# Attention, routing and expert loop of a decoder step, rebuilt: paired half-height score matmuls, x1 kept on chip, tokens placed by matmul

### What is the reference?

```python
s = einsum('...hgd,...hkd->...hgk', q, k) * HEAD_DIM ** -0.5      # 8 heads, 2 kv heads, 64 wide
p = masked_softmax(s, mask)                                       # selected blocks; window of 512 + self
o = g_cmp * o_cmp + g_slc * o_slc + g_win * o_win
x1 = layer_norm(ALPHA * x + concat(y_ssd, o) @ w_out)             # 1,032 tokens x 1,024
scores = sigmoid(x1 @ router_w)                                   # 64 experts, 4 of 8 groups, top 6
slot_tok = full((cap,), n).at[dest].set(tok_sorted)               # blocks of 128 slots, one expert each
slot_w = zeros((cap,)).at[dest].set(w_sorted)
for i in range(n_blocks):
    acc = acc.at[slot_tok[i]].add(swiglu(x1[slot_tok[i]], w_e[block_e[i]]) * slot_w[i])
y = layer_norm(ALPHA * x1 + acc + swiglu(x1, shared))
```

### What does the change do?

In attention the queries are stored already scaled by -1/8, and a score matmul takes 64 rows of them directly, the two heads of a pair one after the other; GpSimd copies no queries. One VectorE instruction adds the mask to the negated scores, writes them to SBUF and takes their minimum; ScalarE takes the exponential in SBUF. Copies of turned probabilities are split between ScalarE (first 512 columns) and VectorE (the rest). All loops of this step are written out.

In routing, x1 and its transposes of all nine tiles stay in SBUF, the layer norm takes one VectorE pass less, and the shared expert moves out of the loop. Slots are filled by matmuls of one-hot rows that VectorE writes (slot within block against block, times token or weight), and the shared expert runs between them; the scatter to DRAM is gone. Loops are written out.

In the experts' loop the pairs of blocks come in groups of eight, and a group without blocks is skipped by one branch. In the final norm GpSimd and VectorE take all statistics first and gain and bias after that. The clearing of semaphores moves from ahead of the experts to ahead of routing.

```diff
...
-                nc.scalar.copy(k.qrT[:, :, at], pT[:, 1, :].rearrange("p (c r) -> p c r", r=P)[:, :, 0:R])
+                turned = pT[:, 1, :].rearrange("p (c r) -> p c r", r=P)[:, :, 0:R]
+                if R == P:
+                    nc.scalar.activation(k.qrT[:, :, at], turned, ACT.Copy, scale=-SCALE)
...
-                    nc.gpsimd.tensor_tensor(qst[gr][rows, :],
-                                            k.qrT[rows, bass.ds(c, 1), t * P:(t + 1) * P].rearrange("p a n -> p (a n)"),
-                                            scale[rows, :], ALU.mult)
...
+            def scores(s, low, high):
+                t, c, br = pairs[s]
                 k0, n = first_key(t, br), keys(t, br)
-                for i in range(0, n, 512):
+                for i in range(low, min(n, high), 512):
                     w = min(512, n - i)
-                    mm = nc.tensor.matmul(pS[j % 2][:, i // 512, 0:w], qst[gr][:], K[br][:, k0 + i:k0 + i + w],
-                                          start=True, stop=True)
-                mm.then_inc(s_done, 1)
-
-            def scores_staged(t, c, j):
-                if j == 0:
-                    pe.wait_ge(staged, c + (t * 4 + 1))
-                pe.wait_ge(exp_free, c * 4 + (t * 16 + j + 1))
-                scores(t, c, j)
-
-            def turn(t, c, j):
-                br, gr = branch(j)
-                pe.wait_ge(exp_done, c * 4 + (t * 16 + j + 1))
-
-                pe.wait_ge(pt_copied, c * 4 + (t * 16 + j + 1))
-                for i in range(keys(t, br) // P):
-                    mm = nc.tensor.transpose(pT[:, i // 4, (i % 4) * P:(i % 4 + 1) * P], Pr[j % 2][:, i * P:(i + 1) * P],
+                    for gr in range(2):
+                        if i == 0 and s:
+                            pe.wait_ge(masked[gr], s)
+                        rows = slice(gr * 64, gr * 64 + 64)
+                        mm = nc.tensor.matmul(pS[gr][:, i // 512, 0:w], k.qrT[rows, c, t * P:(t + 1) * P],
+                                              K[br][rows, k0 + i:k0 + i + w], start=True, stop=True)
+                        if i + w == n:
+                            mm.then_inc(scored[gr], 1)
...
+            for s in range(NP_ + 2):
+                if s < NP_:
+                    scores(s, 0, 512)
+                if 1 <= s <= NP_:
+                    turn(s - 1, 0)
+                if s >= 2:
+                    values(s - 2, 1)
+                if s < NP_:
+                    scores(s, 512, SEQ)
+                if 1 <= s <= NP_:
+                    turn(s - 1, 1)
+                    values(s - 1, 0)
...
-                nc.vector.tensor_tensor(S[:, n - P:n], S[:, n - P:n], diag[:], ALU.add)
-                if br == 1 and t >= WIN_T:
-                    nc.vector.tensor_tensor(S[:, 0:P], S[:, 0:P], oldest[:], ALU.add)
-                v.drain()
-                nc.vector.tensor_reduce(nm[:, j:j + 1], S[:, 0:n], AX.X, ALU.max, negate=True).then_inc(max_ready, 1)
...
+                mask = mask_win[:, 0:WK] if br and n == WK else mask_sel[:, SEQ - n:SEQ]
+                v.wait_ge(scored[gr], s + 1)
+                if s >= 2:
+                    v.wait_ge(turned_[gr], s - 1)
+                nc.vector.tensor_tensor_reduce(Sm[s % 2][gr][:, 0:n], pS[gr][:].rearrange("p a b -> p (a b)")[:, 0:n], mask,
+                                               1.0, -NEG, ALU.add, ALU.min, nm[:, at:at + 1])
+                v.drain().then_inc(masked[gr], 1)
...
+                    nc.vector.tensor_copy(PT[gr][:, 4:n // P].rearrange("p a b -> p (a b)"), pT[:, 1, 0:n - 512]
+                                          ).then_inc(copied_b[gr], 1)
...
+                nc.scalar.activation(Sm[s % 2][gr][:, 0:n], Sm[s % 2][gr][:, 0:n], ACT.Exp, bias=nm[:, at:at + 1], scale=-1.0,
+                                     accum_out=L[:, at:at + 1])
...
-                    g.indirect_dma_start(d["slot_rows"], bass.IndirectOffsetOnAxis(dest[0:R, t, c:c + 1], 0),
-                                         choice[0:R, t, c], None).then_inc(scattered, 16)
...
+            def place(t):
+                R = rows_of[t]
+                pe.wait_ge(choices_ready, t + 1)
+                for c in range(TOPK):
+                    mm = nc.tensor.matmul(pG[:, 0:2 * NBLK], at_slot[t % 2][0:R, c],
+                                          in_block[t % 2][0:R, c].rearrange("p a n -> p (a n)"),
+                                          start=(t == 0 and c == 0), stop=(t == NT and c == TOPK - 1))
+                mm.then_inc(placed, 1)
...
+            for a in range(NT + 3):
+                if a <= NT:
+                    turn_mix(a)
+                if a == 2:
                     pe.wait_ge(consts, 16 * 13)
-                    pe.wait_ge(x1T_ready, t + 2)
-                    for c in range(DC):
-                        mm = nc.tensor.matmul(pG[0:Rx], xT[:, c, 0:Rx], sgu[:, c], start=(c == 0), stop=(c == DC - 1))
-                    mm.then_inc(gu_done, 1)
-                    for c in range(DC):
-                        mm = nc.tensor.matmul(pR[0:Rx], xT[:, c, 0:Rx], wr[:, c], start=(c == 0), stop=(c == DC - 1))
-                    mm.then_inc(router_done, 1)
-
-            pipeline(pe, step)
+                if a >= 2:
+                    router(a - 2)
+                if a == NT + 1:
+                    gate_up(0)
+                if a <= NT:
+                    project_mix(a)
+                if 1 <= a <= NT + 1:
+                    turn_x1(a - 1)
+                if a == NT + 1:
+                    gate_up(1)
...
+            gate_up(2)
+            turn_h(0)
+            gate_up(3)
+            down(0)
             pe.wait_ge(dv, 2)
+            pe.wait_ge(scores_ready, NT + 1)
             nc.tensor.transpose(pR[0:1], be[:], k.ident[:]).then_inc(pp, 1)
-            pe.wait_ge(slots_loaded, 16)
-            for a in range(2):
-                mm = nc.tensor.transpose(pG[:, a * P:a * P + NBLK], slots[:, :, a], k.ident[0:NBLK, 0:NBLK])
-            mm.then_inc(pp, 1)
+            turn_h(1)
+            gate_up(4)
+            down(1)
+            turn_h(2)
+            gate_up(5)
+            down(2)
+            place(0)
+            turn_h(3)
+            gate_up(6)
+            place(1)
+            place(2)
...
+                nc.vector.scalar_tensor_tensor(out=x, in0=x, scalar=mv[0:R, 0:1], in1=gain[0:R, :], op0=ALU.subtract, op1=ALU.mult)
+                v.drain()
                 v.wait_ge(rstd_ready, t + 1)
-                nc.vector.tensor_scalar(xs[0:R, :], xs[0:R, :], mv[0:R, 0:1], rstd[0:R, 1:2], ALU.subtract, ALU.mult)
-                v.drain()
-                nc.vector.tensor_tensor(xs[0:R, :], xs[0:R, :], gain[0:R, :], ALU.mult)
-                v.drain()
-                nc.vector.tensor_tensor(xs[0:R, :], xs[0:R, :], bias[0:R, :], ALU.add)
+                nc.vector.scalar_tensor_tensor(out=x, in0=x, scalar=rstd[0:R, 1:2], in1=bias[0:R, :], op0=ALU.mult, op1=ALU.add)
...
+            for a in range(NT + 3):
+                if a >= 2:
+                    choose(a - 2, rows_of[a - 2])
+                if a <= NT:
+                    norm(a, rows_of[a])
             v.drain().then_inc(dv, 1)
+            product(0)
+            product(1)
...
+            for t, R in enumerate(rows_of):
+                if t >= 2:
+                    v.wait_ge(placed, t - 1)
+                for c in range(TOPK):
+                    nc.vector.tensor_scalar(at_slot[t % 2][0:R, c], io128[0:R], slotf[0:R, t, c:c + 1], None, ALU.is_equal)
+                    for a, value in enumerate((tokf[0:R, t:t + 1], chosen_w[0:R, t, c:c + 1])):
+                        last = nc.vector.tensor_scalar(in_block[t % 2][0:R, c, a], io128[0:R, 0:NBLK], blkf[0:R, t, c:c + 1],
+                                                       value, ALU.is_equal, ALU.mult)
+                last.then_inc(choices_ready, 1)
+                if t in (1, 4, 6, 8):
+                    n = (1, 4, 6, 8).index(t)
+                    product(n + 5)
+                    add_shared(n + 2)
...
+            for t in range(6, NT + 1):
+                add_shared(t)
...
+        def pairs_of_blocks(eng, nb, body):
+            body(0, True)
+            with eng.Fori(1, GROUP) as i:
+                body(i, False)
+            with eng.Fori(1, NBLK // 2 // GROUP) as group:
+                with eng.If(nb > group * (2 * GROUP)):
+                    with eng.Fori(0, GROUP) as j:
+                        body(group * GROUP + j, False)
...
-            inv_std(0, P)
             for t, R in enumerate(rows):
-                if t < NT:
-                    inv_std(t + 1, rows[t + 1])
+                inv_std(t, R)
+            for t, R in enumerate(rows):
                 add_bias(t, R)
...
-            for t in range(NT + 3):
+            for t in range(NT + 2):
                 if t <= NT:
                     stats_of(t, rows[t])
-                if 1 <= t <= NT + 1:
+                if t >= 1:
```

(233 more changed lines are left out.)

361 lines of the change are left out of this document (148 added, 213 removed).

### What did one profiled run look like?

One profiled execution on the slowest core, in us unless ns is written; L12 is line 12 of the kernel. 1 busy time (PEld: TensorE's weight loads), 2 busy tenths in 40 slices (PEclk: granted clock), 3 DMA queues, 4 the chain that ended last, 5 costly groups with the idle time before them and its releaser, 6 DMA issues. The chain is left out here.

```text
span 2864.4 us, 39048 instructions
## 1 busy us (share of the span) xinstructions
PE 2216.0 (77%) x11359; PEld 1644.9 (57%) x11359; DVE 978.0 (34%) x2216; ACT 426.4 (15%) x881; POOL 523.9 (18%) x753
## 2 busy tenths in 40 slices
PE   7999975527999578998222599940999999999970
PEld 4766745407999456776122344410777777777750
DVE  3344416650000344443388256570111111111113
ACT  1111110000000144444000001000111111111111
POOL 0000001002331143222122000025122222222213
PEclk9999976656999589999566699975999999999995
DMA  6011022018884200000413311101899999999973
GB/s 229 29 48 42 24 76 56 29 43 236 284 285 153 89 8 8 4 4 4 188 62 125 113 63 69 52 11 56 315 356 358 351 353 360 358 346 354 358 227 133
DMA packets 167995, 448.21 MB, mean 156 GB/s; under 512 B 32972, under 2 KB 103541, under 8 KB 141337
## 3 DMA queue, kind: packets, MB, share of 16 engines
q1 hardware_dynamic: 108176, 327.50, 30.3%
q0 software_dynamic: 27744, 94.12, 12.4%
q10 hardware_dynamic: 32000, 25.70, 2.9%
HBM read 391.84 MB, written 69.95 MB: 161 GB/s over the span
## 5 line engine op out<-in xcount | busy, mean ns | idle before, releaser
L888 PE MATMUL ph<-pages,weight_room 128*128 128x128 f32 (+1 forms) x2176 | 260.0, 284 | 22.2 <-DMA pages<-o_kv_cmp_prompt 22.2
L888 PEld LDWEIGHTS ph<-pages,weight_room 128*128 128x128 f32 x2176 | 258.4, 201 | 23.3 <-issue 22.8
L2196 PE MATMUL e_pG<-e_gate,e_xT 128*128 128x256 f32 x1072 | 244.9, 382 | 1.3 <-ACT e_xT L2233 0.8
L2196 PE MATMUL e_pG<-e_up,e_xT 128*128 128x256 f32 x1072 | 242.3, 379 | 0.0
L2210 PE MATMUL e_pY<-e_down,e_hT 128*128 128x512 f32 x536 | 241.2, 593 | 0.5 <-ACT e_hT L2250 0.5
L2196 PEld LDWEIGHTS e_pG<-e_up,e_xT 128*128 128x128 f32 x1072 | 203.7, 190 | 27.7
L2196 PEld LDWEIGHTS e_pG<-e_gate,e_xT 128*128 128x128 f32 x1072 | 200.5, 192 | 26.7 <-ACT e_xT L2233 1.2
L2148 POOL DMA_INDIRECT s_acc<-e_y,add_rows x67 | 106.4, 1589 | 572.2 <-ACT e_y L2267 566.6
L2276 DVE TENSOR_TENSOR e_h<-e_silu,e_pG 128x256 f32<-128x256 f32 x67 | 28.2, 421 | 435.5 <-ACT e_silu L2246 435.5
L2210 PEld LDWEIGHTS e_pY<-e_down,e_hT 128*128 128x128 f32 x536 | 96.8, 190 | 96.9 <-issue 96.8
L1166 PE MATMUL att_pO<-v_rows,probsT 128*128 128x128 f32 x1056 | 143.8, 282 | 0.0
(11 more groups left out here) (456 smaller groups left out, 2992.7 us busy)
## 6 DMA issues: line engine op xcount, KB each, us to landing
e_gate<-i_exp_gate SPq DMA_DIRECT2D x67, 1024.0 KB, 6.8
e_up<-i_exp_up SPq DMA_DIRECT2D x67, 1024.0 KB, 8.8
e_down<-i_exp_down SPq DMA_DIRECT2D x67, 1024.0 KB, 7.8
pages<-i_cache_kv_cmp ACTq DMA_DIRECT2D x192, 128.0 KB, 6.4
pages<-i_cache_kv_cmp SPq DMA_DIRECT2D x192, 128.0 KB, 5.5
pages<-i_cache_kv_cmp POOLq DMA_DIRECT2D x128, 128.0 KB, 5.2
w_in_sb<-i_w_in SPq DMA_DIRECT2D x3, 2048.0 KB, 15.9
weight_room<-i_x SPq DMA_DIRECT2D x8, 512.0 KB
```

Source lines behind the costliest of these rows:

```text
L888: mm = nc.tensor.matmul(ph[h][:, kv * P:kv * P + n], w1[:, kv, c], moving(c, kv), start=(c == 0), stop=(c == EC - 1))
L2196: mm = nc.tensor.matmul(pG[u][:, at:at + FE], xT[u][:, c], w[u][:, c], start=(c == 0), stop=(c == DC - 1))
```

### How fast was the old version?

| what | value |
|---|---|
| median of three runs | 2868.99 us (2868.76 to 2873.95) |
| the profiled execution's own time / its span | 2866.09 us / 2864.4 us |
| mean granted clock of TensorE | 0.87 |
| TensorE busy in the span | 2216.0 us (77%) |
| VectorE, ScalarE, GpSimd busy | 978.0, 426.4, 523.9 us |
| bytes read / written in HBM | 391.84 / 69.95 MB |

### What happened to the run time?

Faster: a run takes 4.9% less time than it did.

The changed kernel took 2729.86 us (2727.5 to 2730.56), against 2868.88 us for the kernel before: a ratio of 0.951, 95% interval 0.9494 to 0.9527, or 139 us less. The profiled span is 2728.4 us. The first fence is the busy time by window after: window, length, each engine (instructions), clock, DMA share, GB/s. The first row answers to the earlier trace rows, the second is routing.

The account below looks back on a forecast made before the run. The prediction took the kernel as a chain of steps, with the prompt's attention bound by TensorE, busy 322 of 383 us. Savings of 80 + 68 + 16 + 3 = 167 us take 2869 to about 2702 us, range 2640 to 2775.

Parts of the forecast that it names:

- the stated range: Whole kernel: 2640 to 2775 us around 2702 us; faster 0.95, same 0.01, slower 0.04.
- the largest term: Attention of the prompt: 80 us saved, of the 167 us forecast in all.
- Attention: 80 us forecast: Attention of the prompt: half-height score pairs side by side, and part of TensorE's 61 us of waiting closed; 80 us.
- The step that failed: Attention's score matmuls: two of 64 rows run side by side in about half the time, saving 59 of some 119 us.
- The forecast's other term: Attention: merged mask and minimum, split copies and lost staging close part of TensorE's 61 us of waiting; put at 21 us.
- Routing: 68 us forecast: Routing: tile from 29.45 to about 18 us frees about 100 us over nine tiles; net 68 us.
- the shared expert would be covered there: Behind routing's loop: the shared expert covers what was 74.36 us of scatter waiting; one-hot writing and placing take some.
- Empty blocks: 16 us forecast: Experts' loop behind the last block: six empty pairs of blocks left of 22, saving about 16 us.
- Final norm: 3 us less forecast: Final norm: perhaps 3 us saved.
- The feared end, 2945 us: Attention: a pair's work runs in series, 8.5 us for each of 64 pairs; attention 545 us, kernel about 2945; slower 0.04.

### Why was the prediction right in routing and wrong in attention?

The kernel went from 2868.88 to 2729.86 us, 139 us less. 167 us were forecast; the time lies inside the stated range, but the largest term had the wrong cause.

**Main cause.** Two steps carry it. With the old routing alone put back the kernel takes 2798.0 us, so the new routing is worth 68 us. With the old attention of the prompt alone put back it takes 2790.3 us, so the new attention is worth about 60 us. The skipped empty blocks give 14 us, as read from the trace.

**Attention: 80 us forecast, about 59 measured, and the reason was wrong.** The step that failed was that score matmuls of 64 rows, two side by side, would save 59 us, half of their column time. They do run side by side: two heads of 512 columns take 1.06 us from start to next start, against 1.72 us on 128 rows. But with 128 rows in every score matmul, and nothing else changed (the heads of a pair are then summed, so only the time counts), attention takes 319.2 us instead of 329.3 and the kernel 2719.4 us. So the halving gained nothing. It need not have cost 10 us either: 7 of them lie in the first 12 of the step's 64 pairs, where the changed kernel had TensorE's lower clock of 1.2 GHz for some 30 us and the one with 128 rows kept 2.4 GHz. In the other 52 pairs, at 2.4 GHz in both, half height takes 293.0 us and full height 289.8.

As far as the runs show, two things take the saving. The scores wait for the score tiles of the pair before, mostly the second head's, which VectorE has not yet masked. With the first scores of a pair put behind older work that wait is gone, and the scores take 74.1 us from start to next start instead of 119.5; but the transposes then wait 41 us for ScalarE's copies and exponentials, and attention gets only 9 us shorter. And behind half-height scores the other matmuls take longer: over the 52 pairs the transposes and values take 59.9 + 125.3 = 185.2 us, behind full-height ones 55.2 + 119.2 = 174.4 us. The Trainium skill, TensorEngine Tiling (Array Packing), Key Properties, says that different tiles work in parallel and that a change of the tiling mode drains TensorE. The trace agrees with the first by the 1.06 us; the second fits these 10.8 us and the 0.205 us from a value matmul to a half-height score matmul, which is 0.112 us to a full-height one, but no row shows a drain as such.

The forecast's other term, that a merged mask, split copies and dropped query copies would close part of the 61 us in which TensorE waited, was put at 21 us; its merged mask alone brought up to 24. The old attention step, rebuilt part by part, took 388.7 us as it was, 380.2 us with its loops written out, 356.0 us with mask and maximum in one VectorE pass that writes to SBUF, and 344.1 us with ScalarE's copies ahead of its exponentials; the changed step takes 329.3 us. Of 59 us, taken in this order, 24 are the merged pass with the earlier release of the score tile (up to 5 of them a longer time at the higher clock), 12 the order on ScalarE, 8.5 the loops, and 15 the rest together. The forecast's sum had neither the order on ScalarE nor the loops. Before, TensorE's transposes waited 41.5 us for copies and 8.8 us for exponentials; after, 1.0 us for copies. What bounded the old step was the chain from score to probabilities to their turned copy, not the matmul columns, although TensorE was shown busy for 322 of 383 us: these first three changes won 45 us and left every matmul as it was. That the step gained 59 us in all, just what was put on the half height alone, is luck. The score matmuls' part of the step, from start to next start, did fall by 59 us, from 178.7 to 119.5; but with 128 rows it is 124.3, so what went was waiting between them.

**Routing: 68 us forecast, 68 measured.** A tile was forecast at about 18 us and takes 17.85, against 29.45; gate and up, down and the turning of the hidden rows, which left the loop, had taken 7.03 + 3.60 + 0.41 us of it. From the first load to the sums behind the loop the step takes 193.6 us instead of 290.0; from there to the experts' first weights 120.1 us instead of 96.0. So 96 us are won in the loop and 24 given back behind it. The forecast said that the shared expert would be covered there. For the most part it is: with seven eighths of its gate and up matmuls left out, about 55 us of TensorE's work by the 7.03 us that one tile's take, routing got only 10 us shorter. Behind the sums TensorE then waited 29 us for VectorE (14.4 us of it for one-hot rows), where it had waited 6 us, and its granted clock there was 0.84 instead of 0.95; how much of the lost gain each explains was not tried.

**Empty blocks: 16 us forecast, 14 measured.** GpSimd's idle time behind the last block fell from 25.66 to 11.75 us. No run put the old loop back alone; this is read from the trace.

**Final norm: 3 us less forecast, 2 us more measured.** It went from 54.0 to 56.2 us. The gains on VectorE and the biases on GpSimd now all come behind the last statistics, and together take from 2696.4 to 2726.2 us. Before, where they took turns, a gain took 1.22 us and a bias 2.34 us; now, side by side, they take 3.36 and 3.32 us at the median. Nine of each would take 32 us one after the other and now take 29.8 us, so running them at the same time gained next to nothing. The forecast's 3 us came without a working, and this wasn't tried by itself.

**The feared end, 2945 us,** assumed that a pair's work would run in series. The wait for the masks exists, 27.8 us of weight loads, but with the turning and values of the pairs before in between, a pair takes 5.1 us (329.3 us over 64 pairs) and not the 8.5 us that were feared.

### What carries over to other kernels?

A busy share of 84% doesn't make an engine the bound: read what its next instruction waited for, group by group, and price a change to the matmuls only where no such wait stands behind them. A pass taken out of a softmax chain, and the order of copies and exponentials on one engine, were worth more here than halving the matmul time. Work moved behind a loop is free only up to the engine that is already busy there, and leaving that work out in a trial shows which waits appear. Before a few microseconds between two runs are read as the worth of an edit, compare the granted clock of the stretch: 7 of the 10 us by which full-height scores were faster lay where one kernel had half the clock of the other.

### What did the runs show of the hardware?

Half-height matmuls in the two halves of the rows ran side by side (1.06 us for what takes 1.72 us at full height), but the first of them started 0.205 us after a value matmul of full height, where a full-height one started after 0.112 us. The same 30 us of the attention step ran at a granted clock of 0.50 in one kernel and 1.00 in another that differed in its score matmuls alone. A VectorE product of two SBUF tiles of 128x1024 took 1.22 us while GpSimd stood still and 3.36 us beside GpSimd's sums of the same size. Writing out the loops was worth 8.5 us in a step where each engine had gone through 24 loop passes.
